# Converting weight copies at other places, and select units with their score products in a row

## The edit

Where copies are asked for (`cast(n)` asks for all up to number n): in slot 0, two after the direct loads, up to 8 only after the load of the next x, then 1.5 per hidden chunk up to 43 instead of 2 up to 56, and up to 50 after the slot's units. In slot 1, up to 54 at the start, up to 62 before the units, then from 70 in twos instead of from 58. In a select unit both row halves' banks are waited for first, the four score products follow each other with the halves in turn, and all feed products come behind them; wide units want 9 and narrow ones 5 (before 7 and 4), attention units 4 (before 5). VectorE's static clock model gets 0.6 for 0.9 us.

```diff
-                main += [("sel", t + 1, b, 7 if width(qb + 1, min(b, 4 * groups(s) - 1) // 4) > 512 else 4)
+                main += [("sel", t + 1, b, 9 if width(qb + 1, min(b, 4 * groups(s) - 1) // 4) > 512 else 5)
                          for b in range(4 * groups(s) + 1)]
...
-                main += [("att", t, u, 5) for u in range(qb + 1)] + [("pv", t, 0, 4)]
+                main += [("att", t, u, 4) for u in range(qb + 1)] + [("pv", t, 0, 4)]
...
                 ins.then_inc(p_hs, 1)
+                for _ in range(n // 2):
+                    next(feed, None)
+                n -= n // 2
             if b < 4 * groups(s):
                 j, g = b // 4, b % 4
                 w = width(qb, j)
-                for r in range(2):
-                    bank = pair(9 * j + 2 * g + r)
-                    for k in range(0, w, 512):
-                        cols = min(512, w - k)
-                        ins = pe.matmul(ps[bank + k // 512][:, 0:cols], qi[half[r], 4 * t4 + g, :, :],
+                bank = [pair(9 * j + 2 * g + r) for r in range(2)]
+                for k in range(0, w, 512):
+                    cols = min(512, w - k)
+                    for r in range(2):
+                        ins = pe.matmul(ps[bank[r] + k // 512][:, 0:cols], qi[half[r], 4 * t4 + g, :, :],
                                         Kix[half[r], j * 1024 + k:j * 1024 + k + cols], start=True, stop=True)
-                    ins.then_inc(p_sc, 1)
-                    for _ in range(n // 2 if r == 0 else n - n // 2):
-                        next(feed, None)
-            else:
-                for _ in range(n):
-                    next(feed, None)
+                        if k + cols == w:
+                            ins.then_inc(p_sc, 1)
+            for _ in range(n):
+                next(feed, None)
...
                 if s == 0:
                     pool.wait_ge(v_aT, f + 1)
-                    cast(NCV + 4 + 2 * (i + 1))
+                    cast(10 + 3 * (i + 1) // 2)
                 elif s == 1 and which[1] == 1:
-                    cast(56 + 2 * (i + 1))
+                    cast(68 + 2 * (i + 1))
...
                 if s == 0:
                     convert(NDIR)
-                    cast(NCV)
+                    cast(2)
+                if s == 1:
+                    cast(54)
...
                 if s == 0 and NST > 1:
                     pool.wait_ge(l_gs, 4)
                     stage_x(1)
+                    cast(NCV)
+                elif s == 1:
+                    cast(62)
...
                 for ev in evs:
                     event(s, *ev)
+            if s == 0:
+                cast(50)
             if 0 <= s < NST - 1:
                 gain_bias(s + 1, 0)
```

More of the change, by code:

```diff
@@ L1255, in dsa @@
                 start = clock
-                clock += {"sel": max(0.9 + 0.23 * n, 1.7), "att": max(1.2 + 0.23 * n, 1.95), "y": 8.0, "hT": 1.0}.get(
+                clock += {"sel": max(0.6 + 0.23 * n, 1.7), "att": max(1.2 + 0.23 * n, 1.95), "y": 8.0, "hT": 1.0}.get(
                     kind, 0.23 * n + (1.0 if kind[0] == "g" else 0.0))
```

## The program it belongs to

```python
x = layer_norm(ALPHA*x + 0.5*swiglu_ffn(x, ffn1_w_gu, ffn1_w_down))
proj = x @ w_in                      # 3672 columns, split into heads
o_gla = gated_linear_attention(...)  # 4 heads, chunks of 64, causal
# sparse attention, 8 heads; the indexer has 8 heads of 64 over one shared key
s = relu(einsum('bqhd,bsd->bqhs', q_idx, k_idx))
score = einsum('bqh,bqhs->bqs', w_idx, s)          # masked: own chunk and earlier
_, idx = lax.top_k(score, 256)
o_dsa = softmax(q @ k[idx] * 64**-0.5) @ v[idx]
x = layer_norm(ALPHA*x + concat(o_gla, o_dsa) @ w_out)
x = layer_norm(ALPHA*x + 0.5*swiglu_ffn(x, ffn2_w_gu, ffn2_w_down))
```

## Where the time went without the edit

| | us |
|---|---|
| device time, median of 3 runs | 4856.26 (4818.27 to 5011.84) |
| device time of the profiled execution | 4824.42 |
| its span, slowest core | 4822.9 |
| TensorE busy | 3991.4 (83%) |
| VectorE busy | 2350.6 (49%) |
| ScalarE busy | 1837.0 (38%) |
| GpSimd busy | 700.0 (15%) |
| mean granted TensorE clock of that core | 0.914 |

### One profiled run, no edit

How to read it: one execution, slowest core, us unless ns; L and a number is a source line. 1 busy time by engine, 2 the same in 40 slices (tenths; PEclk the granted TensorE clock), 3 DMA queues, 4 the chain that set the end, 5 groups by cost and what they waited for, 6 DMA issues and landing times.

```text
span 4822.9 us, 78200 instructions; the slowest of 8 cores (4786.2 to 4822.9 us)
## 1 busy us (share of the span) xinstructions
PE 3991.4 (83%) x27705; PEld 1852.7 (38%) x27705; DVE 2350.6 (49%) x4689; ACT 1837.0 (38%) x2433; POOL 700.0 (15%) x548
## 2 busy tenths in 40 slices
PE   7756467798989898989888898988889889989986
PEld 3422242335333533344333533335333344333442
DVE  2223224453655365734765257662576714755522
ACT  1221122223432344434354354644455445455420
POOL 1220231102210221012010210103101012010011
PEclk9978688899999898989999898999999989989998
DMA  8789959744344433343343433434323343311133
GB/s 154 116 154 171 142 160 163 157 158 154 123 127 147 143 123 125 131 152 112 116 139 100 149 112 99 141 103 155 112 91 132 100 135 105 101 54 34 49 114 113
DMA packets 195844, 598.28 MB, mean 124 GB/s; under 512 B 20240, under 2 KB 20240, under 8 KB 195472
## 3 DMA queue, kind: packets, MB, share of 16 engines
q1 hardware_dynamic: 142704, 449.54, 29.0%
q0 software_dynamic: 52768, 143.74, 16.5%
HBM read 636.12 MB, written 83.95 MB: 149 GB/s over the span
## 4 chain that ended last, share of the span: by engine, by line
PE 50%; DVE 17%; ACT 12%; DMA 11%; issue 7%; POOL 1%; another core or an unknown queue 1%; DVEq 0%; ACTq 0%; POOLq 0%; SPq 0%
PE ps L499 8%; PE ps L477 8%; ACT sb_atp L951 7%; PE ps L484 7%; DVE sb_junk L1189 6%; PE ps L695 6%; DMA sb_ring<-wb 6%; PE ps L591 4%; PE ps L738 3%; DMA wb<-ws 3%; PE ps L717 3%; PE ps L705 3%; PE ps L580 2%; DVE sb_junk L1172 2%; PE ps L771 2%
## 5 line engine op out<-in xcount | busy, mean ns | idle before, releaser
L1189 DVE TENSOR_SCALAR_CACHE_REDUCE sb_junk<-sb_acc,sb_small 128x384 uint8<-128x384 f32 (+29 forms) x360 | 915.4, 2543 | 24.0 <-DVE sb_small L1193 1.2
L477 PE MATMUL ps<-sb_xT,sb_ring 128*128 128x512 bf16 x2816 | 758.4, 397 | 132.4 <-DMA sb_ring<-wb 105.6
L951 ACT ACTIVATE sb_atp<-ps 128x1024 bf16<-128x1024 f32 x528 | 540.2, 1023 | 777.0 <-PE ps L705 777.0
L499 PE MATMUL ps<-sb_ring,sb_aT 128*128 128x512 bf16 x2816 | 706.9, 394 | 112.7 <-DVE sb_aT L1038 47.8
L484 PE MATMUL ps<-sb_xT,sb_ring 128*128 128x512 bf16 x2816 | 735.3, 388 | 5.8 <-DVE sb_aT L1038 5.7
L943 ACT ACTIVATE sb_rhb<-ps,sb_wabs 128x1024 bf16<-128x1024 f32 (+7 forms) x640 | 610.6, 964 | 258.6 <-PE ps L695 255.9
L1030 DVE SCALAR_TENSOR_TENSOR sb_gub<-sb_gub,ps 128x512 f32<-128x512 f32 x352 | 241.6, 686 | 695.5 <-ACT sb_gub L836 683.6
L836 ACT ACTIVATE sb_gub<-ps 128x512 f32<-128x512 f32 x352 | 210.6, 598 | 652.7 <-PE ps L477 618.2
L477 PEld LDWEIGHTS ps<-sb_xT,sb_ring 128*128 128x128 bf16 x2816 | 255.5, 100 | 511.5 <-issue 278.4
L499 PEld LDWEIGHTS ps<-sb_ring,sb_aT 128*128 128x128 bf16 x2816 | 255.2, 100 | 472.7 <-issue 216.1
L484 PEld LDWEIGHTS ps<-sb_xT,sb_ring 128*128 128x128 bf16 x2816 | 255.1, 99 | 370.3 <-issue 119.9
(11 more groups left out here) (126 smaller groups left out, 3556.1 us busy)
## 6 DMA issues: line engine op xcount, KB each, us to landing
sb_ring<-wb SPq DMA_DIRECT2D x654, 512.0 KB, 3.7
sb_Vr<-vd SPq DMA_DIRECT2D x272, 260.0 KB, 2.8
wb<-ws POOLq DMA_DIRECT2D x88, 512.0 KB, 48.8
sb_ring<-ws POOLq DMA_DIRECT2D x50, 512.0 KB, 6.5
sb_gb<-lnp POOLq DMA_DIRECT2D x48, 512.0 KB, 6.3
sb_res<-x SPq DMA_DIRECT2D x32, 512.0 KB, 7.3
hs<-sb_res POOLq DMA_DIRECT2D x32, 512.0 KB, 5.7
sb_res<-hs SPq DMA_DIRECT2D x32, 512.0 KB, 8.1
```

Source lines behind the costliest of these rows:

```text
L477: ins = pe.matmul(ps[bg], wv[:, c, 0:128], xT[:, c, :], start=c == 0, stop=c == 7)
L499: ins = pe.matmul(ps[t4], aT[:, fc, t4 * 128:(t4 + 1) * 128], wv[:, i, :], start=fc == 0, stop=fc == NFC - 1)
L951: act.activation(PT[:, u % 2, :], psum[:, 4 * 512:6 * 512], AF.Exp, scale=0.125).then_inc(a_exp, 1)
L1189: mine(dve.tensor_scalar(junk[:, 0:N], a, cc, 0.0, ALU.is_ge, ALU.add, accum_out=cnt))
```

## On the chip

The kernel now needs 0.54% more time.

The kernel became slightly slower: 4880.48 us in the median of 20 runs (4846.71 to 4999.89) against 4851.67 us before (4818.27 to 5099.43, 20 runs); the ratio is 1.0054, 95% interval 1.0029 to 1.0080. In some executions the cores of a die have a lower granted clock and the time is some per cent longer; the ratios, the profiles and the single times of the last experiment are of the others. The profiled execution took 4872.34 us, on a die (cores 4 to 7) whose granted clock was 0.907; cores 0 to 3 had 0.918 and a median of 4830.6 us against 4812.0 before.

A forecast was written before the change was run, and what follows sets the result against it. It saw TensorE held by weight loads and a late normalisation in the first slots, and select units by bank waits and evictions; minus 50 and minus 15 us made minus 65 from 4824 or 4856: 4785 us, range 4725 to 4845.

The forecast's parts named there:

- 50 us from the copies: First slots: 40 us from the rsqrt no longer held behind copies, 10 us more from a shorter idle stretch of copies.
- 15 us from the select units: Select units: 30 us gained over wide units in slots 2 to 5, slot 6 even, 17 us lost in the last slot.
- A wide unit becomes 3.0 us with nine products instead of 2.8 with seven, a gain of 0.24 us: Some 130 wide select units in slots 2 to 5: each gives back 0.24 us, 30 us in all.
- the bank wait: Select units: both banks must be free first, so two evictions of 1.11 us no longer hide behind a bank swap.
- Slot 6, which the forecast had even: Select units of slot 6: neither gain nor loss expected.
- The loss of 17 us in the last slot: Last slot, where ScalarE already bounds the unit: about 34 units lose 0.5 us each, 17 us.
- About 40 us gone: Slot 0: with 43 instead of 56 copies asked for, the rsqrt at L1366 comes when its data are ready, saving 40 us.
- I take only 10 us more: Copies 54 to 61 go ahead of the second feed forward part, shrinking the copies' idle stretch: 10 us beyond the 40.
- The mechanism that the forecast had found in slot 0: GpSimd executes in order, so its rsqrt started right behind held back copies; TensorE waited 45.8 us for that normalisation.
- All 88 still have to pass at about 6 us each: All 88 copies at about 6 us each: the reason for taking only 10 us more from the shorter idle stretch.

The follow-up runs named there:

- the last experiment: Relu evictions cut to 512 columns: the kernel before took 4795.01 and 4810.24 us; with the order of products changed too, 4705.73 and 4709.54 us.

## Afterwards

### Why the prediction was wrong

The forecast was 4785 us, 65 us faster: 50 us from the copies, 15 us from the select units. Measured was 4880.48 us against 4851.67, ratio 1.0054. The copies alone brought about 12 us, the select units alone cost about 24 us.

**Main cause: in the new order ScalarE sets how long a select unit takes, and the time that the overlapping score products free is waited away.** Before, a select unit used its two pairs of PSUM banks in turn: while ScalarE emptied one (1.11 us), TensorE filled the other. Now the four products are issued together, so both pairs must be empty first, and ScalarE must wait for the products: the wide unit takes the two evictions and ScalarE's idle time, 2.12 + 0.83 = 2.95 us, with seven feed products (those of the feed forward parts, which fill TensorE's time) as with nine, where it took 2.79 us with seven before. The overlap of the row halves is real, score products were busy 176.9 us instead of 355.7, but TensorE's waits on the relu, the sum's eviction, the exp and the mask rose by 246 us. With the order of the products changed alone, counts and copies as before, the kernel took 1.0041 of the time before (1.0021 to 1.0062): the score products were busy some 180 us less, and TensorE waited 201 us more for evictions. With evictions of at most 512 columns (1.26 us for two instead of 2.12) in both kernels, the same change of order made the kernel 95 us faster (4707.6 against 4802.6 us). TensorE's products and VectorE's work are the same in both comparisons, so it is the length of ScalarE's turn that decides the sign.

**"A wide unit becomes 3.0 us with nine products instead of 2.8 with seven, a gain of 0.24 us": right for the unit.** The prediction had the bank wait in its price. Over slots 2 to 6, counting from one unit's first score product to the next's, leaving out each unit that the sum over heads follows, the traces of core 2 give 3.09 us with 8.14 feed products after, 3.05 with 6.91 before. A feed product costs 0.2165 us, so the unit gained about 0.23 us.

**The step that failed is what the sum left out: "attention units 4 (before 5)" had no price.** The prediction counted the two products more in a select unit as time saved. They are taken from attention units, and there they had cost next to nothing: ScalarE's exp bounds these units, and in the traces of core 2 an attention unit of slots 2 to 6 takes 2.41 us in the median with five feed products (261 units before) and 2.41 with four (272 after); over all 350 the means are 2.65 and 2.60 us, with 4.40 and 3.67 products. Worked out from the trace with the select half alone, with a feed product at 0.2165 us, the select units of slots 2 to 5 gained 31 us, as forecast, and the attention units lost 33; these slots took 2160.5 us against 2158.3. The wait on the exp doubled, 90.8 to 177.7 us. Slot 6, which the forecast had even, took 12 us more (661.8 against 649.7). In slots 5 to 7 the attention's start came to wait for the mask (9.2 to 48.1 us in all), while VectorE's own work stayed the same (2350.6 and 2354.5 us). So the select half alone was forecast at 15 us faster and measured at 1.0049 (1.0012 to 1.0087), 27 us more from slot 2 to the end. It comes back to ScalarE's time per unit: with the old counts the wait on the exp stayed at 90.8 us, the wait on the relu grew to 167.7 instead, and the time was the same.

**The loss of 17 us in the last slot: right in size.** From the start of slot 7 to the end the select half alone took 896.9 us against 884.0, 13 us more, with wide units of 2.95 us where those of 1024 columns mostly took 2.36 to 2.83 before. The prediction left out the units that the sum over heads follows: they took 4.0 to 4.2 us in the median before and 5.27 after.

**"About 40 us gone" at the end of slot 0: right.** Slot 1 began at 543.8 us instead of 584.0.

**"I take only 10 us more", 50 us in all from the copies: wrong in slot 1.** The forecast checked which copies were needed when, not what stands behind them in GpSimd's program. Asking earlier (up to 62, then from 70) filled the eight that may be under way before the linear attention's norm was due, and GpSimd, which executes in order, reached that rsqrt at 731.16 us only, 0.57 us behind a held back copy; TensorE waited 34.8 us. The mechanism that the forecast had found in slot 0 was set up again one slot later. The copies alone came to 0.9976 (0.9954 to 0.9997), about 12 us of the 50; this is the second step that failed, the size of the copies' term. With the copies behind number 62 held until the norm was done the ratio was 0.9953 (0.9930 to 0.9976), and slot 2 began 29 us earlier than before instead of 5.

**"All 88 still have to pass at about 6 us each" as what caps the gain of the copies: not the bound.** With copies held until the norm was done slot 2 nevertheless began 24 us earlier than with the same places and no hold (1090.7 against 1114.8 us).

On the overlap, the Trainium skill's "TensorEngine Tiling (Array Packing)", Key Properties, says that different tiles "can execute LdWeights and Matmul in parallel"; the trace agrees, 0.61 us for four products of 64 rows and 512 columns on alternating halves and 0.60 for two in a row on one half. The Trainium skill's "Trainium Kernel Development and Optimization", Best Practices, says that "TensorE tiling speeds up compute but not PSUM evacuation". This case agrees: the score products were busy half as long, the evictions took 0.96 us each in the mean before and after, and the time fell only once the evictions were shortened.

What stays open: how the two halves of the change add up to 1.0054 and not to the product of their ratios, 1.0025. From the intervals of both halves that product is uncertain by some 0.004 either way (an estimate), so it overlaps with the whole's 1.0029 to 1.0080, and no run was made to tell the difference from chance. Open too is what made the mask's wait grow, the counts or the new number in VectorE's clock model; no run changed one without the other.

### What to carry to other kernels

Where one engine's output is drained by another through two buffers, a faster way to fill both at once is worth something only if the drain of both fits behind the work that follows; compare the drain of both plus the drain's idle time between two groups (here 2.12 + 0.83 us) with the cycle before (2.79 us) ahead of counting the saved products. When filler work is moved between kinds of units, price the unit that gives it up as well as the one that takes it: a unit that another engine bounds gives up nothing (here 2.41 us with four products as with five). And when asynchronous requests with a limit are issued by an engine that also computes, list what stands behind each request in its program: here two small rsqrt, of 1 and 3 us, held up TensorE for 45.8 and 34.8 us.

### What the runs showed of the hardware

Score products on alternating row halves overlap almost fully: four of 64 x 512 took 0.61 us from first start to last end, two on the same half 0.60, and the busy time of all 1152 fell from 355.7 to 176.9 us. The idle time of ScalarE between its last eviction and the next, with four products in between, was 0.83 us in slot 5 and slot 7 alike, and 0.83 us in the median with long and short evictions. In pairs, an eviction of 512 columns took 0.63 us against 1.06 of 1024 (1.26 and 2.12 for two), so halving the columns saved 0.43 us and not half.
